# Queries and gates from the keys' split columns, flipped transposes, sums and memory norm inside the heads

### What does this kernel compute?

```python
xn = rmsnorm(h, norm_mix_g)                       # h is (1, 1024, 1024)
proj = xn @ w_in                                  # pool channels u, and q, k, v
# branch A: trailing means of u over 2, 4, 8, 16 rows, minus u, per-group map, scale, projection
y_a = multiscale_pool(u, w_pool_group, pool_scale) @ w_a_proj
# branch B: 8 heads, two softmax maps each, T5 bias, causal in chunks of 64
lam = exp(sum(lambda_q1 * lambda_k1)) - exp(sum(lambda_q2 * lambda_k2)) + lambda_init
a = p[:, :, 0] - lam * p[:, :, 1]                 # p = softmax(q k^T * scale + bias)
y_b = (rmsnorm(a @ v, subln_g) * (1 - lambda_init)) @ w_b_proj
gates = sigmoid(xn @ w_gate + b_gate)
h = h + (g_a * y_a + g_b * y_b) @ w_out
h = h + cross_attention(rmsnorm(h), rmsnorm(mem), w_cq, w_ckv, w_co)   # mem has 256 rows
h = h + square(relu(rmsnorm(h) @ w_ff1)) @ w_ff2
return rmsnorm(h, final_norm_g)
```

### What does the change do?

- Queries and gates take the last 128 columns of the keys' split `x_t` as they stand. The own rows are no longer loaded in rows for this, nor squared, normalized, transposed and split. The reciprocal root is applied to the finished products: ScalarE scales the queries, VectorE the gates.
- The own rows of the keys are in natural order, those used later are reversed. The order is turned where queries, heads and merged rows are transposed: these 24 transposes become products with a flip matrix, which is built once by a store and a load.
- The eight trailing sums move out of the stage before the heads: GpSimd makes its part in heads 1 to 4, VectorE in heads 2 to 5, two a head. Their columns are put together in head 0. Squares, root, scaling and transposes of the memory move to heads 4 and 5.
- Raw weight buffers for the early stage grow from four to six, and three split buffers are added for the query weights; ScalarE instead of GpSimd makes the high parts of the first half of the query weights. The product for the bias rows goes behind the first keys.

```diff
-    for i in range(3):
-        _place(("bias rows", i), (1, 3, 5)[i])
-        _step("bias rows", i)
     first_keys(0)
     v_job(0, 0)
-    for r in range(3):
-        _transposes("own", r, bank=(6, 7, 4)[r])
+    for i in range(3):
+        _place(("bias rows", i), 5 + i)
+        _step("bias rows", i)
     v_job(0, 1)
     sum_squares(0)
     first_keys(1)
     rstd_rows(0)
+    v_job(0, 2)
     sum_squares(1)
-    v_job(0, 2)
+    for i in range(2):
+        _place(("q", i), 6 + i)
+    linear("q", 0)
     rstd_rows(1)
     v_job(0, 3)
-    for i in range(2):
-        _place(("q", i), i)
-    linear("q", 0, hi=2)
-    for i in range(4):
-        _transposes("mem", i, bank=(6, 7, 2, 6)[i], high=False)
-    linear("q", 0, lo=2)
-    linear("q", 1, hi=1)
     _transposes("q heads", 0, bank=6)
-    linear("q", 1, lo=1)
+    linear("q", 1)
+            if h == MEM_AT:
+                for i in range(2):
+                    _transposes("mem", i, high=False)
             if h % 2:
                 for j in range(4):
                     v_job((h + 1) // 2, j)
+                    if h == MEM_AT and j < 2:
+                        _transposes("mem", 2 + j, high=False)
...
+HIGH_EARLY = (FIRST["q", 0], FIRST["q", 1])
 HIGH_ACT = FIRST["ck", 1]
 HIGH_AHEAD = 2
 RAW_POOLS = [
     (0, 4, 0, END, None),
-    (4, 1, FIRST["v", 1], END, ("scores", 1, 0)),
-    (5, 2, FIRST["ck", 1] + 1, END, ("gate", HEADS - 1, 1)),
+    (5, 2, 0, END, None),
+    (4, 1, FIRST["k", HEADS - 1], END, ("scores", 6, 0)),
...
 SPLIT_POOLS = [
     (0, 4, 0, END, None),
+    (12, 1, FIRST["q", 0], FIRST["q", 1], None),
+    (13, 1, FIRST["q", 0], FIRST["k", 1], ("k", 0, 0, 1)),
+    (14, 1, FIRST["q", 0], FIRST["k", 1], ("k", 0, 1, 1)),
...
-        XOL = keep("own_t_lo", [P, KT, P], F32R)
+        XOH = XTH[:, 1, :, HALF - P:]
+        XOL = XTL[:, 1, :, HALF - P:]
...
             load_units(0, 1)
+            load_x(0)
+            load_units(1, 2)
             sp.dma_start(TABLE[:], t["bias_table"]).then_inc(table_loaded, 16)
-            load_x(0)
-            load_units(1, 3)
-            sp.dma_start(XS[:], t["x_own"][0:P, :]).then_inc(own_loaded, 16)
-            sp.dma_start(XHALO[:], t["x_own"][P:XW, :]).then_inc(own_loaded, 16)
+            load_units(2, 3)
             load_x(1)
+            sp.wait_ge(stats_set, 4)
+            sp.dma_start(flip_scratch, FROW[:]).then_inc(flip_stored, 16)
+            load_units(3, 6)
             sp.dma_start(ROWS[:], t["rows"].partition_broadcast(P)).then_inc(rows_loaded, 16)
-            load_units(3, 4)
+            sp.wait_ge(flip_stored, 16)
+            src = flip_scratch[0:1, 0:1]
+            sp.dma_start(FLIP[:], bass.AP(src.tensor, src.offset, [[1, P], [1, P]])).then_inc(flip_loaded, 16)
+            load_units(6, 8)
...
                 sp.wait_ge(*in_sbuf("bias rows", i))
             sp.dma_start(row_scratch, BR[:]).then_inc(bias_stored, 16)
-            sp.wait_ge(tensor_done, DONE["own", 2])
             sp.dma_start(MASK[:], t["front_mask"].partition_broadcast(P)).then_inc(mask_loaded, 16)
+            load_units(8, 9)
             sp.wait_ge(bias_stored, 16)
...
             load_bias(0)
-            load_units(4, 7)
-            sp.wait_ge(x_lo, KT + KT // 2)
-            sp.wait_ge(x_summed, KT - 1 + KT // 2 - 1)
-            for i in range(2):
-                sp.dma_start(MN[:, i, :], t["mem"][0, i * P:(i + 1) * P, :]).then_inc(mem_loaded, 16)
-            for n in range(4):
-                store_pooled(n)
-            load_units(7, 11)
-            for n in range(4, 6):
-                store_pooled(n)
-            load_units(11, split_before_bias(0))
-            store_pooled(6)
+            load_units(9, split_before_bias(0))
             load_bias(1)
-            store_pooled(7)
-            sp.wait_ge(bias_stored, 16)
             sp.dma_start(GATE[:], t["b_gate"][0].partition_broadcast(P)).then_inc(gate_bias_loaded, 16)
...
+                if h == MEM_AT - 1:
+                    for i in range(2):
+                        sp.dma_start(MN[i][:], t["mem"][0, i * P:(i + 1) * P, :]).then_inc(mem_loaded, 16)
...
+                if h - 2 in POOL_AT:
+                    load_units(loaded, loaded + 2)
+                    loaded += 2
+                    for n in range(2 * h - 6, 2 * h - 4):
+                        store_pooled(n)
                 load_units(loaded, split_before_bias(h))
...
-            high_parts(0, 3)
+            high_parts(0, HIGH_EARLY[0])
             sum_squares(0, 1, KT)
-            high_parts(3, 4)
             sum_squares(1, 1, KT)
...
-            pool.wait_ge(own_t, 3)
-            windows(0, 2)
-            high_parts(4, 5)
-            windows(2, 6)
-            high_parts(5, 11)
-            windows(6, 2 * GROUPS)
-            high_parts(11, split_before_bias(0))
+            high_parts(HIGH_EARLY[1], split_before_bias(0))
             for h in range(1, HEADS):
                 mask_bias(h)
                 high_parts(split_before_bias(h - 1), split_before_bias(h) if h < HEADS - 1 else HIGH_ACT)
+                if h in POOL_AT:
+                    pool.wait_ge(own_t, 1)
+                    windows(2 * h - 2, 2 * h)
...
+            def flipped(what, tile, i):
+                bank = fill(what)
+                for c in range(4):
+                    n = slice(i * HALF + c * P, i * HALF + (c + 1) * P)
+                    ins = mm(bank[:, c * P:(c + 1) * P], tile[:, n], FLIP[:], start=True, stop=True)
+                ins.then_inc(tensor_done, 1)
...
             def q_heads(i):
                 wait_taken("q", i)
-                columns(("q heads", i), QN[:], i)
...
             first_keys(0)
             v_job(0, 0)
+            bias_rows()
+            v_job(0, 1)
             pe.wait_ge(columns_loaded, 16)
-            pe.wait_ge(own_scaled, 2)
-            for r in range(3):
-                transposes(("own", r), [tile[:, k * P:(k + 1) * P] for k in range(3 * r, min(3 * r + 3, KT))
-                                        for tile in (XS[:], XHALO[:])])
-            v_job(0, 1)
             pe.wait_ge(stats_set, 2)
             sum_squares(0)
             first_keys(1)
             rstd_rows(0)
+            v_job(0, 2)
             sum_squares(1)
-            v_job(0, 2)
+            half("q", 0, (XOH, XOL))
             rstd_rows(1)
             v_job(0, 3)
-            for r in range(3):
-                wait_taken("own", r)
-            half("q", 0, (XOH, XOL), hi=2)
-            pe.wait_ge(mem_scaled, 2)
-            for i in range(4):
-                transposes(("mem", i), [MN[:, m, k * P:(k + 1) * P] for k in (2 * i, 2 * i + 1) for m in range(2)])
-            half("q", 0, (XOH, XOL), lo=2)
-            half("q", 1, (XOH, XOL), hi=1)
+            pe.wait_ge(flip_loaded, 16)
             q_heads(0)
-            half("q", 1, (XOH, XOL), lo=1)
+            half("q", 1, (XOH, XOL))
...
-                columns(("heads", i), O[:].rearrange("p h e -> p (h e)"), i)
+                flipped(("heads", i), O[:].rearrange("p h e -> p (h e)"), i)
...
-                columns(("merged", i), NAT[0][:], i)
+                flipped(("merged", i), NAT[0][:], i)
...
-            act.wait_ge(own_loaded, 32)
-            square("own", XS[:], XSQ[:], SS[:, C_OWN:C_OWN + 1])
-            square("halo", XHALO[:], XSQ[0:HALO, :], SS[0:HALO, C_OWN + 1:C_OWN + 2])
-            root("own", C_OWN, 2)
-            act.wait_ge(squared, SQUARED["halo"])
...
+            def early_high(lo, hi):
+                for u in range(lo, hi):
+                    act.wait_ge(w_loaded[RAW[u][0]], 16 * LOADS[u])
+                    slot, after = SPLIT[u]
+                    if after:
+                        act.wait_ge(tensor_done, after)
+                    A(WH[slot][:], WR[RAW[u][0]][:], ACT.Copy).then_inc(w_hi_act, 1)
+            early_high(HIGH_EARLY[0], HIGH_EARLY[0] + 3)
             x_roots(0)
             v_out(0, 0, 1)
             v_out(0, 1, 2)
+            early_high(HIGH_EARLY[0] + 3, HIGH_EARLY[1])
...
+            def q_take(i):
+                finished("q", i, 3)
+                bank = BANK["q", i][0]
+                A(QN[:, i * HALF:(i + 1) * HALF], PS[bank], ACT.Copy,
+                  scale=RS[:, C_X + ST - 1:C_X + ST]).then_inc(bank_free[bank], 1)
+            act.wait_ge(x_rstd, 2)
+            q_take(0)
             rstd_row(1)
-            root("mem", C_MEM, 2)
...
                     exp(h, m)
+                    if h == MEM_AT:
+                        act.wait_ge(rstd_ready, NORM["mem"])
+                        A(MN[m][:], MN[m][:], ACT.Copy, scale=RS[:, C_MEM + m:C_MEM + m + 1]).then_inc(mem_scaled, 1)
...
+                if h == MEM_AT - 1:
+                    act.wait_ge(mem_loaded, 32)
+                    for i in range(2):
+                        square(("mem", i), MN[i][:], MSQ[:], SS[:, C_MEM + i:C_MEM + i + 1])
+                    root("mem", C_MEM, 2)
...
+                    for i in range(2):
```

(179 more changed lines are left out.)

86 lines of the change are left out of this document (36 added, 50 removed).

### Where does the old version spend its time?

How to read it: one execution, slowest core, us unless ns; L and a number is a source line. 1 busy time by engine, 2 the same in 40 slices (tenths; PEclk the granted TensorE clock), 3 DMA queues, 4 the chain that set the end, 5 groups by cost and what they waited for, 6 DMA issues and landing times.

```text
span 555.4 us, 7264 instructions; the slowest of 8 cores (539.9 to 555.4 us)
## 1 busy us (share of the span) xinstructions
PE 504.4 (91%) x2802; PEld 430.8 (78%) x2802; DVE 373.3 (67%) x446; ACT 288.1 (52%) x437; POOL 116.4 (21%) x77
## 2 busy tenths in 40 slices
PE   1989977999999999999997869999898898998995
PEld 0678954889988998889986868788687676886884
DVE  0886998777057704572177767989774488976895
ACT  1863642333143212331243888756775569978682
POOL 0599676243023401431141000000000000000000
PEclk9979988999999999999998979999999999998998
DMA  7947184854032700471089989979994599999981
GB/s 187 299 101 208 63 239 135 208 125 142 1 84 75 222 1 15 138 182 46 1 154 323 255 240 283 296 269 274 291 323 171 153 327 322 322 275 318 294 332 44
DMA packets 65378, 107.40 MB, mean 193 GB/s; under 512 B 3336, under 2 KB 25096, under 8 KB 65088
## 3 DMA queue, kind: packets, MB, share of 16 engines
q1 hardware_dynamic: 65200, 106.86, 65.5%
q10 hardware_dynamic: 144, 0.09, 0.1%
HBM read 104.27 MB, written 2.66 MB: 193 GB/s over the span
## 4 chain that ended last, share of the span: by engine, by line
PE 54%; DVE 16%; DMA 14%; ACT 9%; issue 4%; POOL 2%; SPq 0%; DVEq 0%; ACTq 0%; POOLq 0%
PE bank L844 16%; PE bank L846 15%; PE bank L845 15%; DVE w_lo L1549 6%; ACT w_hi L1218 3%; DMA w_raw<-in_w_in 3%; DMA w_raw<-in_w_ckv 3%; DMA w_raw<-in_w_ff 3%; PE transpose_banks L869 3%; DMA w_raw<-in_w_co 3%; DMA x_t<-in_x_keys_t 2%; POOL w_hi L767 1%; PE score_banks L906 1%; PE score_banks L907 1%; PE bank L922 1%
## 5 line engine op out<-in xcount | busy, mean ns | idle before, releaser
L1549 DVE TENSOR_TENSOR w_lo<-w_raw,w_hi 128x1024 fp32r<-128x1024 f32 x170 | 212.4, 1287 | 38.9 <-ACT w_hi L1218 19.9
L1218 ACT ACTIVATE w_hi<-w_raw 128x1024 fp32r<-128x1024 f32 x128 | 130.2, 1054 | 37.1 <-DMA w_raw<-in_w_ff 12.6
L767 POOL TENSOR_SCALAR w_hi<-w_raw 128x1024 fp32r<-128x1024 f32 x42 | 55.2, 1323 | 102.5 <-PE bank L846 63.5
L844 PE MATMUL bank<-w_hi,x_t_hi 128*128 128x256 f32 x256 | 74.6, 292 | 0.9 <-DVE w_lo L1549 0.9
L845 PE MATMUL bank<-w_lo,x_t_hi 128*128 128x256 f32 x256 | 73.6, 288 | 0.0
L846 PE MATMUL bank<-w_hi,x_t_lo 128*128 128x256 f32 x256 | 73.6, 287 | 0.0
L1673 DVE CUSTOM_DVE_ANT_0 scores<-score_banks,bias_tile 128x1024 f32<-128x1024 f32 x16 | 19.6, 1224 | 69.0 <-PE score_banks L907 69.0
L844 PE MATMUL bank<-x_t_hi,w_hi 128*128 128x512 f32 x128 | 52.5, 410 | 0.4 <-DVE w_lo L1549 0.3
L844 PEld LDWEIGHTS bank<-w_hi,x_t_hi 128*128 128x128 f32 x256 | 50.4, 197 | 1.9 <-DVE w_lo L1549 1.5
L844 PE MATMUL bank<-w_hi,act_t_hi 128*128 128x512 f32 (+1 forms) x120 | 47.6, 397 | 4.5 <-DVE act_t_lo L1851 3.0
L846 PE MATMUL bank<-x_t_hi,w_lo 128*128 128x512 f32 x128 | 51.1, 400 | 0.0
(11 more groups left out here) (216 smaller groups left out, 1038.2 us busy)
## 6 DMA issues: line engine op xcount, KB each, us to landing
w_raw<-in_w_ff SPq DMA_DIRECT2D x64, 512.0 KB, 14.0
w_raw<-in_w_in SPq DMA_DIRECT2D x32, 512.0 KB, 9.8
w_raw<-in_w_gate SPq DMA_DIRECT2D x16, 512.0 KB, 9.3
w_raw<-in_w_ckv SPq DMA_DIRECT2D x16, 512.0 KB, 14.8
x_t<-in_x_keys_t SPq DMA_DIRECT2D x8, 512.0 KB, 11.3
bias_tile<-row_scratch SPq DMA_DIRECT2D x8, 512.0 KB, 6.5
w_raw<-in_w_b_proj SPq DMA_DIRECT2D x8, 512.0 KB, 10.0
w_raw<-in_w_a_proj SPq DMA_DIRECT2D x8, 512.0 KB, 12.2
```

Of the source, the lines that this page charges most:

```text
L767: nc.gpsimd.tensor_scalar(WH[slot][:], WR[RAW[u][0]][:], 1.0, 1.0, ALU.mult, ALU.mult).then_inc(w_hi, 1)
L844: mm(acc, ah, bh, start=start, stop=False)
L1218: A(WH[slot][:], WR[RAW[high][0]][:], ACT.Copy).then_inc(w_hi_act, 1)
L1549: V.tensor_tensor(WL[slot][:], WR[RAW[split][0]][:], WH[slot][:].bitcast(F32), ALU.subtract).then_inc(w_lo, 1)
```

### How fast was the old version?

| | before |
|---|---|
| time, median of 3 runs | 559.86 us (556.94 to 597.28) |
| time of the profiled execution | 557.23 us |
| its span, slowest core (core 6) | 555.4 us; all cores 539.9 to 555.4 us |
| mean granted TensorE clock of core 6 | 0.972 |
| busy in the span: PE (TensorE), DVE (VectorE) | 504.4 us (91%), 373.3 us (67%) |
| busy in the span: ACT (ScalarE), POOL (GpSimd) | 288.1 us (52%), 116.4 us (21%) |
| moved by DMA | 107.40 MB, mean 193 GB/s |

### Did it help?

The edit cost 0.59% of the run time.

The change made the kernel slightly slower: 560.5 us (median of 20 runs, 556.9 to 582.77) against 557.13 us for the kernel before (20 runs, 554.5 to 598.02). The ratio is 1.0059, with a 95% interval from 1.0036 to 1.0083. The highest times of both are executions in a slower state, with a lower granted clock, which the ratio leaves out.

The account below looks back on a forecast made before the run. The prediction took VectorE's supply of split weights to bound TensorE before the first scores. It took 12 us off there, 2 us back in the heads and 1 to 2 us for flips: about 9 us off, 550 us, from 540 to 560.

Parts of the forecast that it names:

- The gain before the heads: Before the first scores, TensorE's path gets 12 us shorter, and the shift should reach the end.
- waits for low parts and for the own rows: Before the first scores, about 6 of TensorE's 8.8 us of waits go.
- transposes: Before the first scores, TensorE no longer transposes own columns, which saves 3 us.
- a clock that stays up: Before the first scores, TensorE's granted clock no longer drops, which saves 3 us.
- the price of the sums inside the heads: Heads 2 to 5: two sums a head add some 3 us on VectorE, mostly hidden by value products; 2 us lost.
- The flips: Transposes that become products with a flip matrix cost 1 to 2 us.
- The slower side: Heads 0 to 5: sums, late weight splits and ScalarE's extra splits make TensorE stand 4 us a head; about 572 us, chance 0.08.

### Why was the prediction wrong?

The forecast was 550 us, from 540 to 560, some 9 us less than the 559.86 us it had for the kernel before, with a chance of 0.49 for a change within 2% and of 0.08 for slower. Measured were 560.5 us against 557.13, a ratio of 1.0059. That this is within 2% is luck: a gain of 13.8 us before the heads and a loss of 20 us in them nearly cancelled, and the loss was forecast at a tenth of that.

- **The gain before the heads was there, as argued.** The forecast put 12 us on it: 6 of waits for low parts and for the own rows, 3 of transposes, and 3 of a clock that stays up. The heads start 13.8 us earlier (73.2 instead of 87.0 us). From the first key product to the first score TensorE's idle time fell from 7.89 to 2.41 us, its busy time from 63.51 to 56.19, and the mean granted clock rose from 0.93 to 0.97 (slowest core of either). How the 7.3 us of busy time divide between transposes and clock was not measured.
- **The step that failed is the price of the sums inside the heads.** The trailing sums had moved onto VectorE in heads 2 to 5. The forecast took 2 us back for them, held that the value products, which stand at the end of odd heads, hide them, and looked for the cost in even heads. It is the other way round. Even heads 2 and 4 lost 1.1 us each (18.1 to 19.2), odd heads 3 and 5 lost 6.8 and 9.1 (41.6 to 48.4 and 50.7). A value product cannot start before VectorE has made the low parts of its weights; the sums stood ahead of the low parts of the value weights in VectorE's order, so they delayed those products instead of hiding behind them.
- **Main cause of the outcome:** about 4 us of trailing sums at that place in VectorE's order (177.56 to 181.52 us in head 3) made TensorE stand 3.2 us for the second unit of the value weights in each of heads 3 and 5; in head 3 it then ran at a granted clock of 0.57 for 4 us. With shorter stands for other weights, its waits are 4.3 us in head 3 and 4.9 to 5.2 in head 5 on every core. With the sums of heads 3 and 5 alone moved behind that unit's low part (and two memory transposes of head 5 moved later), the kernel took 551.47 us, ratio 0.984 (0.9784 to 0.9895; the kernel before took 560.16 us beside it), these heads took 4.3 and 6.1 us less, and their waits were 1.1 us. With all eight sums there it took 549.44 us, ratio 0.9779 (0.9728 to 0.983), with no work left out.
- **The sums themselves were under-sized.** The forecast had 3 us for two, without the small last operation of each. In head 3 they take 3.96 us, in head 5 5.2 us: the small edge operations last 1.06 to 2.33 us where GpSimd works beside them, and 0.22 us where it does not.
- **The even heads' sums reach into the next head.** With only the odd heads' sums moved, head 3 still took 44.1 us, and TensorE stood 1.1 us near its start for weights of the next keys; with none in even heads it took 41.6, without that stand.
- **What else moved is small.** With the memory norm cut to one column the ratio was 1.0026 (0.9999 to 1.0054), and head 5 was 0.4 us shorter; the memory's transposes cost TensorE 2.1 us before and 2.2 after, only in another place. The flips (the transposes that became products) were forecast at 1 to 2 us; TensorE is busy some 2.9 us longer with them (medians over the cores: 1.7 to 2.1 us for the queries, 2.0 to 3.5 for the heads, 0.9 more for the merged rows). No run takes them out, so what they cost in the end is open; from head 6 to the last matmul, where two of the three lie, the kernel after takes 1.2 us less.
- **The slower side was right in kind but not in place:** VectorE's sums and late splits were to delay the second half of the keys, so that TensorE stands 4 us in each of six heads and loses clock, for 572 us. Stands of that size came in two of them, 3 and 5, for the value weights.

In head 3 the 3.2 us of standing cost more than that, because the granted clock behind them was 0.57 for 4 us, and then 1.00 again. TensorE: Matmul & The Clock Gate, a page of the Trainium skill, says in "What's actually happening" that idleness lowers the array's clock to half and activity releases it. The trace agrees in head 3; in head 5 of the same core (core 4) a stand of 3.2 us was followed by a clock of 1.00.

### What carries over to other kernels?

Work moved off a crowded stage needs a slot in the program order of its new engine: ask which operation stands right behind it, and who waits for that one. Here the engine was idle for more than ten microseconds a little later in the same head, and the same eight sums cost 15 us in one place and next to nothing in the other. Here the long products hid work only behind their last operand, not ahead of it.

### What did the runs show of the hardware?

VectorE and GpSimd can fall into two different patterns in the same code. Before the heads VectorE makes the second eight low parts of x (128 x 512 each) while GpSimd adds squares. On all eight cores of the changed kernel's profile the durations of the eight add up to 5.9 us; on five cores of the run with VectorE's part of the sums left out, on three with all sums moved and on one with those of heads 3 and 5 moved, they add up to 14.9 us. On these nine cores the time from the first key product to the first score was 66.7 to 69.7 us, where the other 31 cores of the five profiles (with that of the memory norm cut to one column) took 57.9 to 61.0 us. The code of that stage is the same in all of these. The first fence has both groups in the changed kernel, core 4, and the second those of core 7 with the sums left out (start, duration; x8 are eight in a row).

```profile
33.94 5.37 DVE L1636 SCALAR_TENSOR_TENSOR x_t_lo<-x_t,columns,x_t_hi 128x512 fp32r<-128x512 f32 x8
33.76 6.67 POOL L825 TENSOR_TENSOR x_rstd<-x_rstd,x_t_squared 128x512 f32<-128x512 f32 x1
```

```profile
35.56 14.35 DVE L1636 SCALAR_TENSOR_TENSOR x_t_lo<-x_t,columns,x_t_hi 128x512 fp32r<-128x512 f32 x8
36.55 10.04 POOL L825 TENSOR_TENSOR x_rstd<-x_rstd,x_t_squared 128x512 f32<-128x512 f32 x6
```

In the first, VectorE's eight operations run one behind the other, some 0.7 us each, and a single GpSimd addition lasts from just before the first until after the last of them, 6.67 us; the addition behind it, with VectorE idle, took 1.27 us. In the second the two engines alternate: VectorE's operations take 1.40 to 2.84 us each, most of them about 1.77, and GpSimd's six additions some 1.55. The first pattern is the faster one here, as TensorE waits for VectorE's low parts. What decides which of the two it is was not tried. SBUF — State Buffer, a page of the Trainium skill, states in "Who interferes with whom" that a VectorE instruction with two SBUF inputs contends with a GpSimd instruction that reads SBUF, and that the port pair they share is an exclusive lock. The two patterns agree with that: in neither do both engines keep their pace.
